# The fourth weight buffer lent to expert rows through the middle of the program, weights fetched one unit at a time into three, expert slots placed inside the first top-k and inside tile 0's layer norm, keys copied by ScalarE

## The chip, the core and the metric

One NeuronCore of one Trainium2 chip runs the program. The metric is the time of one execution on the device in microseconds (us). Below, PE is TensorE, DVE is VectorE, ACT is ScalarE, POOL is GpSimd and SP is SyncE. PEld is TensorE's loading of weights. MB are 10^6 bytes; a transfer of 1024 KB is 1.05 MB.

## What is computed

Two transformer blocks, one after the other, on 256 tokens of width 2048, all in fp32. The first block is attention (two kinds of heads) and a layer of experts, which looks up 128 pairs of rows for each token; the second is two layers of hybrid attention. Cut to what matters:

```python
# block 1
h = rms_norm(x); proj = h @ w_in                      # 8 groups of 4 heads: "fox" and "mla" in turn
x = x + (attention(...) * sigmoid(gates)) @ w_out
h2 = rms_norm(x)
q = h2 @ w_peer_q                                     # 8 expert heads
# each head: top 16 of 128 scores twice, top 16 of their 256 sums -> 16 expert ids, softmax weights w
x = x + sum_k w[k] * gelu(dot(h2, peer_u[id_k])) * peer_v[id_k]     # 8*16 = 128 ids for every token
# block 2, two layers
proj = x @ w_in_2[l]; y = [diff_attention, dilated_attention, conv] * silu(gates)
x = layer_norm(ALPHA * x + y @ w_out_2[l])
```

## The kernel before

**Tiles and passes.** The 256 tokens are two tiles (t = 0, 1) of 128 tokens, one token to a partition. PE runs these passes one after the other (`PASSES`): ("a",0) block 1's attention of tile 0, ("e",0) the expert queries of tile 0, ("a",1), ("e",1) the same for tile 1, then ("b",0,0) and ("b",1,0), both layers of block 2 for tile 0, then ("b",0,1) and ("b",1,1), the same for tile 1.

**Weights.** Every pass streams its weights in *units* of 128 x 2048 fp32, 1.05 MB each (8 KB to a partition), in the order of `STREAM`. They go into `ring`, which has RING = 4 buffers. SP issues them; before each it waits until PE has used the unit that lay there. In the passes ("a",1), ("b",0,0) and ("b",1,0), from the row that `PAIRED` gives on, two neighbouring units lie side by side in memory (`place`, `in_pairs`) and come as one transfer of 2.1 MB (16 KB to a partition) into two neighbouring buffers, once both are free (`FETCHES`, L1098 the wait, L1106 the pair, L1108 and L1101 the single ones). PE takes a unit in `units` (L1495, projections) or `out_units` (L1535) and its kin.

**Expert rows.** For each tile 128 *slots* gather one row of `peer_u` for every token, and 128 more one row of `peer_v`: 512 gathers n = 0 to 511 of 1.05 MB each, issued by POOL in that order (`gather`, L1049, an indirect DMA). Each has its buffer in `BUF[n]`: buffers 0 to 5 are `rows` (buffer 5 holds the top-k's work area during ("e",0)), buffer 6 (= NB) is a row of `hrow`, open for 24 <= n < 228 and n >= 256. A gather waits until DVE has used what lay there (`row_used`). DVE works a slot in `slot()`: for a u row the dot product with the normed input (L408), for a v row the weighted addition into `x_sb` (L415). Slots lie in DVE's program at fixed places: `stage(m)` says how many belong to a stage, `mix(f)` works them up to the share f. The numbers of slots are in `EMIX` (expert passes), `MIX1` (block 1) and `MIX2` (block 2).

**What sets the order around the change.** Each engine runs its own list in order. DVE's top-k of ("e",t) is `choose` (L736 to L800), one call for each of four scores i, with EMIX[t][1+i] slots behind it. The layer norm at the end of ("b",0,0) is `layer_end`: `layer_stats` (L619 to L624, ends in a signal to ACT), `layer_rs` (L629, waits for ACT's square root L1450), then the four scalings L994, for which PE's next pass waits (L1507). `take_kT` (L543) copies transposed keys from PSUM to SBUF on DVE; L711 does it for the rotary part. SP starts the weights of ("b",0,1) only once 508 of the 512 slots are used, and PE starts that pass once all 512 are (`x_final`, L837).

## Time and profile before

| what | us |
|---|---|
| median of 3 runs (3172.92 to 3176.2) | 3173.63 |
| the profiled execution, its own time | 3173.82 |
| its span (first to last instruction) | 3172.0 |
| PE busy in it | 2524.1 (80%) |
| DVE busy | 1926.6 (61%) |
| POOL busy | 1035.2 (33%) |
| ACT busy | 530.9 (17%) |
| moved by DMA | 1193.55 MB |

The span is cut into 40 slices of 79.3 us on the page. It has three parts. Up to about 530 us PE works on tile 0 alone with weights alone; from there to about 2590 us all 512 gathers run beside the weights of four passes; behind that the last two passes run with weights alone. A digit of the DMA line is the busy share of the 16 DMA engines, the line under it is what they moved. What lies around the span in the profiled execution is 1.8 us.

### The profile page before, as it was taken

How to read it: one execution, taken by the hardware profiler on the slowest of the kernel's cores; microseconds unless marked ns; L12 is line 12 of the kernel's file. 1: busy time of each engine (PE TensorE's matmuls, PEld its weight loads, DVE VectorE, ACT ScalarE, POOL GpSimd, SP SyncE). 2: the span in 40 equal slices, each digit the busy share in tenths (PEclk: the TensorE clock that was granted, in tenths of full speed). 3: DMA queues.
4: the chain of work that ended last, by engine and by line, in shares of the span. 5: the costliest groups of instructions: out<-in, count | busy, mean ns of one | idle time of the engine just before them, and what ended most of it. 6: DMA issues, size and time to landing. Idle time of an engine off the chain costs nothing.

```text
span 3172.0 us, 20545 instructions
## 1 busy us (share of the span) xinstructions
PE 2524.1 (80%) x6976; PEld 1227.4 (39%) x6976; DVE 1926.6 (61%) x2991; ACT 530.9 (17%) x1370; POOL 1035.2 (33%) x649
## 2 busy tenths in 40 slices
PE   8999999937667668586879675566786579999998
PEld 4444444413333234233435332222543234444443
DVE  1656545877576667666895656665676653442544
ACT  3222122111102101011104201011410001111111
POOL 0000000345353444443343434433453424400710
PEclk9999999968879878788999887788888889999999
DMA  9888888999999999999999999999999999988887
GB/s 342 294 305 293 292 287 314 406 422 423 424 423 424 424 421 424 423 413 421 418 421 424 422 425 424 422 405 424 424 423 423 424 359 323 313 290 298 282 290 243
DMA packets 152425, 1193.55 MB, mean 376 GB/s; under 512 B 16568, under 2 KB 20296, under 8 KB 23552
## 3 DMA queue, kind: packets, MB, share of 16 engines
q1 hardware_dynamic: 73328, 644.12, 53.9%
q0 software_dynamic: 74192, 538.86, 40.9%
q10 hardware_dynamic: 4800, 9.25, 0.8%
q8 instruction: 56, 0.92, 0.1%
q14 instruction: 49, 0.40, 0.0%
HBM read 1190.07 MB, written 2.10 MB: 376 GB/s over the span
## 4 chain that ended last, share of the span: by engine, by line
DMA 40%; PE 38%; DVE 13%; POOL 5%; issue 3%; ACTq 1%; ACT 1%; DVEq 0%; SPq 0%
PE psP L1495 26%; DMA rows<-in_peer_u,tk 19%; DMA rows<-in_peer_v,tk 15%; PE psO L1535 6%; POOL rows L1049 4%; DVE rows L408 4%; DMA hrow<-in_peer_v,tk 3%; DVE x_sb L415 3%; DMA ring<-in_w 1%; PE psO L1551 1%; DMA hrow<-in_peer_u,tk 1%; PE psO L1871 1%; PE psX L1619 1%; POOL hrow L1049 1%; ACTq L1303 1%
## 5 line engine op out<-in xcount | busy, mean ns | idle before, releaser
L1495 PE MATMUL psP<-ring,hT 128*128 128x512 f32 x3584 | 1656.7, 619 | 140.8 <-DMA ring<-in_w 127.3
L1495 PEld LDWEIGHTS psP<-ring,hT 128*128 128x128 f32 x3584 | 699.2, 199 | 1012.2 <-issue 890.6
L1049 POOL DMA_INDIRECT rows<-in_peer_u,tk x222 | 375.7, 1692 | 996.4 <-DVEq L810 513.9
L415 DVE SCALAR_TENSOR_TENSOR x_sb<-rows,tk,x_sb 128x2048 f32<-128x2048 f32 x223 | 524.3, 2351 | 232.3 <-DMA rows<-in_peer_v,tk 212.9
L408 DVE CUSTOM_DVE_ANT_0 rows<-rows,hrow 128x2048 f32<-128x2048 f32 x222 | 504.3, 2291 | 228.0 <-DMA rows<-in_peer_u,tk 223.6
L1049 POOL DMA_INDIRECT rows<-in_peer_v,tk x223 | 390.4, 1751 | 474.8 <-DVE x_sb L415 393.9
L1535 PE MATMUL psO<-ring,work 128*128 128x512 f32 x832 | 390.8, 625 | 42.8 <-issue 27.4
L432 DVE STREAM_TRANSPOSE work<-work 32x128 f32<-32x128 f32 (+2 forms) x864 | 271.1, 314 | 150.7 <-ACT work L1368 83.2
L1535 PEld LDWEIGHTS psO<-ring,work 128*128 128x128 f32 x832 | 164.9, 203 | 241.0 <-issue 232.3
L1495 PE MATMUL psP<-ring,work 128*128 128x512 f32 (+1 forms) x288 | 122.4, 579 | 22.6 <-DMA ring<-in_w 22.1
L1181 ACT ACTIVATE work<-work,small 128x256 f32<-128x256 f32 (+1 forms) x128 | 56.6, 443 | 430.8 <-DVEq L529 430.8
L1657 PE MATMUL psX<-kst,work 128*128 128x128 f32 x68 | 16.0, 380 | 136.6 <-DVEq L557 124.6
L408 DVE CUSTOM_DVE_ANT_0 hrow<-hrow 128x2048 f32<-128x2048 f32 x34 | 77.9, 2290 | 49.5 <-DMA hrow<-in_peer_u,tk 48.7
L415 DVE SCALAR_TENSOR_TENSOR x_sb<-hrow,tk,x_sb 128x2048 f32<-128x2048 f32 x33 | 77.6, 2351 | 42.7 <-DMA hrow<-in_peer_v,tk 40.2
L1062 POOL COPY work<-work 128x120 f32<-128x120 f32 x2 | 0.6, 281 | 301.3 <-ACT work L1399 301.3
L1049 POOL DMA_INDIRECT hrow<-in_peer_u,tk x34 | 60.8, 1787 | 103.0 <-DVE tk L408 81.5
L1495 PEld LDWEIGHTS psP<-ring,work 128*128 128x128 f32 x288 | 57.2, 202 | 83.9 <-issue 81.3
L1049 POOL DMA_INDIRECT hrow<-in_peer_v,tk x33 | 60.0, 1818 | 88.9 <-DVE x_sb L415 71.6
L1551 PE MATMUL psO<-ring,work 128*128 128x512 f32 x176 | 80.7, 617 | 6.1 <-DMA ring<-in_w 4.8
L1350 ACT ACTIVATE work<-kst,cols 128x128 f32<-128x128 f32 x248 | 76.0, 388 | 44.1 <-PE psO L1871 44.1
L1068 POOL TENSOR_TENSOR work<-work 128x512 f32<-128x512 f32 x60 | 76.2, 1271 | 4.7
L1871 PEld LDWEIGHTS psO<-work 128*128 128x128 f32 x496 | 63.2, 200 | 25.1 <-issue 14.3
(374 smaller groups left out, 1674.9 us busy)
## 6 DMA issues: line engine op xcount, KB each, us to landing
ring<-in_w SPq DMA_DIRECT2D x334, 1024.0 KB, 5.3
ring<-in_w SPq DMA_DIRECT2D x119, 2048.0 KB
...
rows<-in_gate_bias SPq DMA_DIRECT2D x1, 2048.0 KB, 12.5
...
```

Source lines behind the costliest of these rows:

```text
L408: V.tensor_tensor_reduce(out=row_buf(n), in0=row_buf(n), in1=hrow[:, t, :], scale=1.0, scalar=0.0, op0=ALU.mult, op1=ALU.add, accum_out=do ...
L415: V.scalar_tensor_tensor(out=x_sb[:, t, :], in0=row_buf(n), scalar=dots[t][:, k:k + 1], in1=x_sb[:, t, :], op0=ALU.mult, op1=ALU.add).then ...
L432: own.add(V.transpose(dst[b_:b_ + 32, :, a_:a_ + 32], src[a_:a_ + 32, :, b_:b_ + 32]))
L1049: pool.indirect_dma_start(out=row_buf(n), out_offset=None, in_=a["peer_u" if s < SLOTS else "peer_v"], in_offset=bass.IndirectOffsetOnAxis ...
L1068: own.link(T(cacc, cacc, csq, ALU.add))
L1181: ins = A(W4[:, j, :], W4[:, j, :], ACT.Exp, bias=negm[:, 4 * u + j:4 * u + j + 1], accum_out=lsum[:, 4 * u + j:4 * u + j + 1])
L1303: act.dma_start(lnc, a["log_count"][:, :, P:S]).then_inc(bias_in, 16)
L1350: ins = A(diag[n % 2][:, c, :], ident, ACT.Copy, scale=col("conv_w", (l * CC + c) * TAPS + k))
L1495: last = MM(psP[:, c % 2, 0:wide], src[:, kk, :], w[:, k, :], start=(kk == 0 and not begun), stop=(kk == 4 * nu - 1))
L1535: last = MM(psO[:, d, :], src[:, k, :], w[:, d, :], start=(bool(first) and k == 0), stop=(k == 3 and d >= ends))
L1551: last = MM(psO[:, d, :], src[:, k, :], w[:, k, :], start=False, stop=(k == 3))
L1871: last = MM(psO[:, 0, P * m:P * (m + 1)], diag[n % 2][:, m, :], convh[:, m, k:k + P], start=(k == 0 and m == 0), stop=(k == TAPS - 1 and m ...
```

## The change

- **Buffers.** From the first unit of ("a",1) to the last of ("b",1,0), weights go into buffers 0 to 2 of `ring` alone. Buffer 3 becomes row buffer 8 (`NB + 2`) for gathers 12 <= n <= 506; its first gather waits until PE has used the last unit in it (`LENT`), and the first unit of ("b",0,1) (`BACK`) waits until the last such row is used. Row buffer 6 opens at n = 12 in place of 24. Row buffer 7 (`NB + 1`), a free part of `kv`, holds rows for 262 <= n < 384.
- **Weights singly.** `PAIRED`, `FETCHES`, `place` and `in_pairs` go; every unit is a transfer of its own, and the host's layout is plain.
- **Slots.** `EMIX[0]` is [0,1,4,4,4] and was [0,1,3,5,3], `MIX1[0]` is 10 and was 11. In `choose` of tile 0 with i > 0, half of the stage's slots are worked ahead of the second top-16. In `layer_end` of ("b",0,0) the last `mix(1.0)` stands between `layer_stats` and `layer_rs`; it stood ahead of `layer_stats`.
- **Keys.** `take_kT`, and the rotary part for the groups that PE turns, move from DVE to ACT, right behind ACT's copy of the queries.

```diff
-EMIX = [[0, 1, 3, 5, 3], [10, 6, 6, 6, 0]]
+EMIX = [[0, 1, 4, 4, 4], [10, 6, 6, 6, 0]]
-MIX1 = [11, 28, 21, 35, 21, 34, 20, 33, 25]
+MIX1 = [10, 28, 21, 35, 21, 34, 20, 33, 25]
...
-    return list(range(NB - 1)) + ([NB - 1] if n >= NB + sum(EMIX[0]) else []) + ([NB] if 24 <= n < 228 or n >= 256 else [])
+    return list(range(NB - 1)) + ([NB - 1] if n >= NB + sum(EMIX[0]) else []) + ([NB] if 12 <= n < 228 or n >= 256 else []) + \
+        ([NB + 1] if 2 * SLOTS + 6 <= n < 3 * SLOTS else []) + ([NB + 2] if 12 <= n <= 4 * SLOTS - 6 else [])
...
-PAIRED = {("a", 1): 24, ("b", 0, 0): 8, ("b", 1, 0): 8}
...
+MIDDLE = [("a", 1), ("e", 1), ("b", 0, 0), ("b", 1, 0)]
+FIRST_MIDDLE = [_u for _u, _s in enumerate(STREAM) if _s[0] in MIDDLE][0]
+LAST_MIDDLE = [_u for _u, _s in enumerate(STREAM) if _s[0] == ("b", 0, 1)][0]
+PLACE = []
+for _u in range(len(STREAM)):
+    _few = FIRST_MIDDLE <= _u < LAST_MIDDLE
+    PLACE.append(min(range(RING - 1 if _few else RING), key=lambda s: max([w for w in range(_u) if PLACE[w] == s], default=s - RING)))
...
+            if b == NB + 2:
+                return ring[:, RING - 1, :]
+            if b == NB + 1:
+                return kv[:, 3072:5120]
...
+                    if t == 0 and i:
+                        mix(0.5)
                     best = gates[t][:, 32 * i:32 * (i + 1)]
...
                 if r == 1:
                     add_out(t, ALPHA, 0.92)
-                    mix(1.0)
                     layer_end(l, t, r)
...
             def layer_end(l, t, r):
                 layer_stats(t, r)
+                if r == 1:
+                    mix(1.0)
...
+                if BUF[n] == NB + 2 and NB + 2 not in BUF[:n]:
+                    _, _, _, was, reached = STREAM[LENT]
+                    pool.wait_ge({"proj": proj_ready, "used": unit_used, "bank": bank_done}[was], reached)
...
+                if u == BACK:
+                    sp.wait_ge(row_used, LAST_LENT + 1)
...
+            def take_kT(kind, t, i, l):
+
+                act.wait_ge(qkT_done, seen["qkT"])
+                gain = {"fox": "fk_g", "mla": "mk_g"}.get(kind)
+                dst, src = key_parts(kind, i, l, t)[-1], v3(psX[:, 1, :], P)
+                (A(dst, src, ACT.Copy, scale=col(gain)) if gain else A(dst, src, ACT.Copy)).then_inc(kT_ready, 1)
```

The change numbers its lines anew, so an instruction that stays carries another line behind it (L408 becomes L400, L787 becomes L766, L994 becomes L974). On SP, the weights of ("a",1) from its first row to its last, before:

```order
L1108 DMA ring<-in_w 128x2048 x8
L1108 DMA ring<-in_w 128x1280
L1108 DMA ring<-in_w 128x2048 x17
L1108 DMA ring<-in_w 128x1024
L1106 DMA ring<-in_w 128x4096 x15
L1108 DMA ring<-in_w 128x2048
L1108 DMA ring<-in_w 128x1024
L1106 DMA ring<-in_w 128x4096 x15
L1108 DMA ring<-in_w 128x2048
L1108 DMA ring<-in_w 128x1024
L1106 DMA ring<-in_w 128x4096 x15
L1108 DMA ring<-in_w 128x2048
L1108 DMA ring<-in_w 128x1024
L1106 DMA ring<-in_w 128x4096 x7
```

and now:

```order
L1084 DMA ring<-in_w 128x2048 x8
L1084 DMA ring<-in_w 128x1280
L1084 DMA ring<-in_w 128x2048 x17
L1084 DMA ring<-in_w 128x1024
L1084 DMA ring<-in_w 128x2048 x31
L1084 DMA ring<-in_w 128x1024
L1084 DMA ring<-in_w 128x2048 x31
L1084 DMA ring<-in_w 128x1024
L1084 DMA ring<-in_w 128x2048 x31
L1084 DMA ring<-in_w 128x1024
L1084 DMA ring<-in_w 128x2048 x14
```

The 128x4096 transfers, two units in one, are gone; 128x2048 ones stand for them. From ("b",0,0) to ("b",1,0) the same happens to 67 more pairs. On DVE, in the top-k of tile 0 (`choose`, i = 2), before, from the sums of the two halves to the second search for positions:

```order
L782 CAST rows<-rows 128x64
L787 TENSOR_TENSOR rows<-rows 128x512
L736 MAX tk<-rows 128x8 x2
L738 MAX_INDEX rows<-tk,rows 128x8 x2
L740 MATCH_REPLACE rows<-tk,rows 128x256 x2
L742 MAX tk<-rows 128x8 x2
L744 MAX_INDEX rows<-tk,rows 128x8 x2
```

and now, with two slots (an `ISA` row to 128x2048 with its 128x1 row is one slot):

```order
L761 CAST rows<-rows 128x64
L766 TENSOR_TENSOR rows<-rows 128x512
L400 ISA rows,tk<-rows,hrow 128x2048
L400 ISA tk 128x1
L400 ISA rows,tk<-rows,hrow 128x2048
L400 ISA tk 128x1
L715 MAX tk<-rows 128x8 x2
L717 MAX_INDEX rows<-tk,rows 128x8 x2
L719 MATCH_REPLACE rows<-tk,rows 128x256 x2
L721 MAX tk<-rows 128x8 x2
L723 MAX_INDEX rows<-tk,rows 128x8 x2
```

Behind the stage stand two slots then, where five stood. On DVE, at the end of ("b",0,0), before, from the addition of the fourth part of the output to the scalings that PE waits for:

```order
L579 SCALAR_TENSOR_TENSOR x_sb<-x_sb,psO 128x512
L581 TENSOR_REDUCE small<-x_sb 128x1
L408 ISA rows,tk<-rows,hrow 128x2048
L408 ISA tk 128x1
L619 TENSOR_SCALAR small<-small 128x1
L620 TENSOR_TENSOR small<-small 128x1
L621 TENSOR_TENSOR small<-small 128x1
L622 TENSOR_SCALAR small<-small 128x1
L624 SCALAR_TENSOR_TENSOR small<-small 128x1
L629 RECIPROCAL small<-small 128x1
L994 TENSOR_SCALAR x_sb<-x_sb,small 128x512 x4
```

and now:

```order
L564 SCALAR_TENSOR_TENSOR x_sb<-x_sb,psO 128x512
L566 TENSOR_REDUCE small<-x_sb 128x1
L604 TENSOR_SCALAR small<-small 128x1
L605 TENSOR_TENSOR small<-small 128x1
L606 TENSOR_TENSOR small<-small 128x1
L607 TENSOR_SCALAR small<-small 128x1
L609 SCALAR_TENSOR_TENSOR small<-small 128x1
L400 ISA ring,tk<-ring,hrow 128x2048
L400 ISA tk 128x1
L614 RECIPROCAL small<-small 128x1
L974 TENSOR_SCALAR x_sb<-x_sb,small 128x512 x4
```

The last slot stands behind the statistics, where DVE waits for ACT's square root, and its row lies in `ring`.

## Rows read from the trace of the kernel before

**Rows 1.** Page, the span in 40 slices.
```profile
PE   8999999937667668586879675566786579999998
DMA  9888888999999999999999999999999999988887
GB/s 342 294 305 293 292 287 314 406 422 423 424 423 424 424 421 424 423 413 421 418 421 424 422 425 424 422 405 424 424 423 423 424 359 323 313 290 298 282 290 243
```

**Rows 2.** Windows: length, PE, PEld, DVE, ACT, POOL busy, PEclk, DMA share, GB/s.
```profile
580.00:595.00 15.00, 15.00 (x36) 6.65 (x35) 14.50 (x19) 1.17 (x3) 6.80 (x4) 1.00 0.95 338
1355.00:1365.00 10.00, 9.68 (x23) 3.79 (x21) 9.47 (x5) 2.08 (x8) 5.54 (x3) 1.00 0.93 338
2100.00:2110.00 10.00, 9.70 (x24) 4.93 (x25) 9.57 (x5) 4.49 (x13) 6.79 (x3) 0.78 0.73 280
```

**Rows 3.** DMA of 600 to 720: packets and bytes; queue, packets, MB, share of 16 engines.
```profile
DMA packets 6939, 50.62 MB, mean 422 GB/s; under 512 B 761, under 2 KB 761, under 8 KB 762
...
q1 hardware_dynamic: 2381, 17.37, 34.7%
```

**Rows 4.** DMA of 1700 to 2060, the same.
```profile
DMA packets 17207, 152.53 MB, mean 424 GB/s; under 512 B 1899, under 2 KB 1899, under 8 KB 1899
...
q1 hardware_dynamic: 3704, 54.13, 35.5%
```

**Rows 5.** DMA of 720 to 1340 and, below the dots, of 2120 to 2560.
```profile
DMA packets 30061, 262.43 MB, mean 423 GB/s; under 512 B 3349, under 2 KB 3349, under 8 KB 3733
...
DMA packets 20997, 186.48 MB, mean 424 GB/s; under 512 B 2338, under 2 KB 2338, under 8 KB 2338
```

**Rows 6.** DMA of 1345 to 1350, gathers alone.
```profile
DMA packets 290, 2.11 MB, mean 423 GB/s; under 512 B 32, under 2 KB 32, under 8 KB 32
```

**Rows 7.** Page part 6, the paired fetches.
```profile
ring<-in_w SPq DMA_DIRECT2D x119, 2048.0 KB
```

**Rows 8.** Queues of 626 to 638 and, below the dots, of 1824 to 1832.
```profile
q0 software_dynamic: 356, 2.57, 51.6%
q1 hardware_dynamic: 348, 2.48, 49.7%
...
q1 hardware_dynamic: 142, 2.08, 61.1%
q0 software_dynamic: 177, 1.29, 38.9%
```

**Rows 9.** Timeline of the first top-k: start, us, instruction [idle before <-releaser].
```profile
560.92 2.29 DVE L408 CUSTOM_DVE_ANT_0 rows<-rows,hrow 128x2048 f32<-128x2048 f32 x1 [0.19 <-DVE tk L800]
...
587.29 2.75 POOL L1049 DMA_INDIRECT rows<-in_peer_u,tk  x1 [17.60 <-DVE tk L408]
```

**Rows 10.** Timeline, pass ("a",1), around 1350.
```profile
1331.38 4.84 DVE L415 SCALAR_TENSOR_TENSOR x_sb<-rows,tk,x_sb 128x2048 f32<-128x2048 f32 x2 [2.58 <-DMA rows<-in_peer_v,tk]
...
1345.61 3.75 PE L1603 MATMUL psX<-work,kst 16*128 16x512 f32 x4 [16.68 <-DVE work L706]
...
1356.23 2.35 DVE L415 SCALAR_TENSOR_TENSOR x_sb<-rows,tk,x_sb 128x2048 f32<-128x2048 f32 x1 [0.21 <-DVE small L528]
```

**Rows 11.** Timeline, the norm behind ("b",0,0).
```profile
2093.06 2.29 DVE L408 CUSTOM_DVE_ANT_0 rows<-rows,hrow 128x2048 f32<-128x2048 f32 x1
...
2096.42 0.29 ACT L1450 ACTIVATE small<-small 128x1 f32<-128x1 f32 x1 [3.31 <-DVEq L625]
...
2097.55 1.97 PE L1507 MATMUL psX<-kst,x_sb 128*128 128x128 f32 x8 [22.25 <-DVE x_sb L994]
...
2099.98 4.82 DVE L415 SCALAR_TENSOR_TENSOR x_sb<-rows,tk,x_sb 128x2048 f32<-128x2048 f32 x2
```

**Rows 12.** Instructions of line L543: duration min/median/max, first and last start.
```profile
L543 DVE TENSOR_SCALAR work<-psX,cols x8: 743/746/747, 715.9 to 1434.6; 128x512 f32<-128x512 f32 x8
L543 DVE COPY kv<-psX x6: 684/688/692, 1684.8 to 2470.4; 128x512 f32<-128x512 f32 x6
```

**Rows 13.** Timeline, PE at the turn to ("b",0,1).
```profile
2576.50 7.03 PE L1551 MATMUL psO<-ring,work 128*128 128x512 f32 x16
2591.74 2.94 PE L1507 MATMUL psX<-kst,x_sb 128*128 128x128 f32 x12 [8.21 <-DVEq L837]
```

More of the change, by code:

```diff
@@ L142 @@
             STREAM.append((("b", 1, 0), len(_order) - 4 + _d, UNIT, "bank", _ended["bank"]))
[L145 to L169 removed]
+MIDDLE = [("a", 1), ("e", 1), ("b", 0, 0), ("b", 1, 0)]
[5 more added lines that the diff above has]
+    PLACE.append(min(range(RING - 1 if _few else RING), key=lambda s: max([w for w in range(_u) if PLACE[w] == s], default=s - RING)))
+BEFORE = [max([w for w in range(u) if PLACE[w] == PLACE[u]], default=None) for u in range(len(STREAM))]
+ARRIVE = [(PLACE[u], 16 * PLACE[:u + 1].count(PLACE[u])) for u in range(len(STREAM))]
+LENT = [u for u in range(FIRST_MIDDLE) if PLACE[u] == RING - 1][-1]
+BACK = [u for u in range(LAST_MIDDLE, len(STREAM)) if PLACE[u] == RING - 1][0]
 class Count:
@@ L348, in build @@
         arrived = [sem(f"unit_arrived{i}") for i in range(RING)]
-        row_in = [sem(f"row_in{b}") for b in range(NB + 1)]
+        row_in = [sem(f"row_in{b}") for b in range(NB + 3)]
         N_IN = 4
@@ L934, in layer2 @@
                         dve.sem_inc(conv_dve, 1)
-                    if t == 0:
-                        take_kT(kind, t, i, l)
-                    elif g < 2:
+                    if t == 1 and g < 2:
                         turn_k(kind, i, l, g)
@@ L1090, in _ @@
             sp.dma_start(x_sb[:, 0, D // 2:D], a["x"][:, 0, D // 2:D]).then_inc(x_in, 16)
-            for u, many in FETCHES:
-                p, row, n, how, count = STREAM[u]
+            for u, (p, row, n, how, count) in enumerate(STREAM):
                 if (p, row) == (("b", 0, 1), 0):
                     sp.wait_ge(row_used, 4 * SLOTS - 4)
-                for old in range(u - RING, u - RING + many):
-                    if old >= 0:
-                        _, _, _, was, reached = STREAM[old]
-                        sp.wait_ge({"proj": proj_ready, "used": unit_used, "bank": bank_done}[was], reached)
-                s = u % RING
-                if p[0] == "e":
-                    sp.dma_start(ring[:, s, 0:n], a["wq"][row]).then_inc(arrived[s], 16)
-                else:
-                    block, half = place(p, row)
-                    src = a["w1"][block] if p[0] == "a" else a["w2"][p[1], block]
-                    if many == 2:
-                        sp.dma_start(ring[:, s:s + 2, :].rearrange("p a d -> p (a d)"), src).then_inc(arrived[s], 16)
-                    else:
-                        sp.dma_start(ring[:, s, 0:n], src[:, UNIT * half:UNIT * half + n]).then_inc(arrived[s], 16)
+                if BEFORE[u] is not None:
+                    _, _, _, was, reached = STREAM[BEFORE[u]]
+                    sp.wait_ge({"proj": proj_ready, "used": unit_used, "bank": bank_done}[was], reached)
+                if u == BACK:
+                    sp.wait_ge(row_used, LAST_LENT + 1)
+                s = PLACE[u]
+                src = a["w1"][row] if p[0] == "a" else a["wq"][row] if p[0] == "e" else a["w2"][p[1], row]
+                sp.dma_start(ring[:, s, 0:n], src[:, 0:n]).then_inc(arrived[s], 16)
                 if u == 8:
@@ L1284, in layer1 @@
                         A(qrT, v3(psX[:, 0, 0:256], P), ACT.Copy).then_inc(qT_ready, 1)
+                        A(rope_parts(i, t)[-1], v3(psX[:, 1, 0:256], P), ACT.Copy).then_inc(kT_ready, 1)
                     exps(S0, t, 0)
@@ L1479, in unit @@
                 pe.wait_ge(arrived[s], reached)
-                return ring[:, u % RING, :]
+                return ring[:, PLACE[u], :]
             def begin(key):
```

39 lines of the change are left out of this document (6 added, 33 removed).

## The prediction

> **What bounds the kernel now.** I read the slices of the page first, then windows, then the DMA queues by stretch, then the timeline at three holes. In the slices [rows 1] PE is full up to slice 7 and from slice 34 on, while DMA moves about 300 GB/s: there PE's matmuls are the bound, and the weights only follow. From slice 8 to slice 32 PE has room in most slices, but DMA stands at 9 and moves 413 to 425 GB/s: that is the highest rate that the trace shows for long, so there the bytes are the bound. All 512 gathers and the weights of four passes, whose sum the change leaves alone, must pass before the last two passes can start. At that turn PE sits idle for 8.21 us until the last slot is in [rows 13]. So the end moves by two things: the **rate** at which the middle moves its bytes, and the **holes** in which neither queue has work. Work of DVE, ACT or POOL in the middle counts only where it makes or fills a hole.
>
> The holes: 15 us at 338 GB/s, 10 us at 338 and 10 us at 280 [rows 2]. The rate between holes, over three stretches with paired weights, is (152.53 + 262.43 + 186.48) MB in 1420 us = 423.5 GB/s [rows 4, 5]. Against it the holes lose 15 x 85.5/423.5 = 3.0 us, 10 x 85.5/423.5 = 2.0 us and 10 x 143.5/423.5 = 3.4 us: 8.4 us in all, the most that more buffers can give.
>
> **Weights singly: a loss.** 119 pairs of 2.1 MB [rows 7], 249.6 MB, become 238 single transfers. From 600 to 720 all weights of before are single too, beside the same gathers, and DMA is full: 50.62 MB in 120 us = 421.8 GB/s [rows 3], 0.40% under the paired stretches. Paired weights flow at 54.13 MB in 360 us [rows 4], so 249.6 MB of them fill 1660 us. 1660 x 0.0040 = **6.6 us** lost. From below: gathers alone, which have runs of 8 KB as well, reach 423 GB/s [rows 6], 0.12% under, 2.0 us. From above: a paired MB takes 0.355 x 360/54.13 = 2.361 us of the 16 engines, a single one 0.347 x 120/17.37 = 2.397 us [rows 3, 4]; 0.036 x 249.6 = 9.0 us. I take 6.6, since rows 3 is the same mixture that the whole middle will be.
>
> The Trainium skill (DMA: Bandwidth & Descriptors, "Anatomy of one DMA") gives each DMA a fixed 2.0 us beside its bytes. Were that exposed, an estimate from this page is 119 x 2.0 = 238 us more, some 3410 us. Rows 3 speak against it: with several transfers in flight single units run at 421.8 GB/s.
>
> **Hole 1, the first top-k: closes.** DVE works three slots from 560.92, then searches; POOL's next gather is at 587.29, after 17.60 us of waiting for DVE [rows 9]. By 580 what was in flight has landed in the five row buffers, and the weights alone run at the pace of PE, which is busy throughout [rows 2]. The change puts two slots into the middle of each `choose`, some 10 us ahead of its end, and opens two more row buffers from n = 12. The gathers behind slots 5 and 6, and 12 and 13 in the new buffers, go out before 587, so some 4 MB of rows are waiting through 580 to 595. Gain **3.0 us**, at least 2.5. The gather n = 12 has two new waits, for PE's transposes of tile 1 and for the lent buffer; all later gathers are queued behind it on POOL. Both are over by about 579, and 12 is due later than 580, so they cost nothing. One slot more (2.3 us of DVE) stands in the top-k instead of the first stage of ("a",1): DMA is full beside it, nothing.
>
> **Holes 2 and 3: mostly close.** The sum of buffers does not grow here: 4 for weights and 7 for rows become 3 and 8. Yet in both holes the engine that stalls is waiting for rows first. At 1331.38 DVE waits for a row, and the step that PE waits for, idle for 16.68 us, comes behind its slots [rows 10]; then DVE has nothing to free until 1356.23. At 2093.06 it is the same: the last slots, then the norm, then PE, idle for 22.25 us [rows 11]. With a weight buffer fewer, the ring is full one unit sooner, and the rows alone get the rate one unit (2.5 us) sooner. DVE's step, PE's restart and DVE's next slot come up to 2.5 us sooner, while the buffers run full at the same moment. So 2.5 us of each hole can go, but not more than the hole has: 2.0 and 2.5. Of these I count 1.7 and 2.5, since single units also restart the queue after one freed buffer instead of two; from below nothing, from above 2.0 and 3.4. The u rows from 262 to 383 have a ninth buffer besides, but no hole stands there.
>
> **The slot in the norm.** It ran in 2.3 us ahead of the statistics and now covers ACT's square root, 0.29 us [rows 11], with its two handovers: **0.4 us** off the chain that ends hole 3. If the row is late, ACT is not to blame and nothing is gained: 0 to 0.4.
>
> **Keys by ACT.** 14 copies in the middle, 8 x 0.746 and 6 x 0.688 us [rows 12], leave DVE, some 10 us of its work and its waits for PE's transposes. ACT is busy for 17% of the span and takes them behind the queries' copy, so PE's scores can start up to 0.7 us later. What hides both is the DMA bound; without that cover, it is DVE's 10 us that would come back as a gain. I count 0, from 1 us lost to 1 us gained. The one in tile 0, PE's stretch, has a unit of matmuls in front of the step that needs it: 0. SP has 119 issues more and only waits otherwise: 0. The new wait ahead of ("b",0,1) is for at most 507 used slots, and SP waits for 508 there anyway: 0.
>
> **Sum**, against the profiled execution's own 3173.8 us: + 6.6 - 3.0 - 1.7 - 2.5 - 0.4 = - 1.0, so 3172.8; the median of the runs is 0.2 us lower, and I say **3172.5**.
>
> **Rivals.**
>
> *Faster: single units cost little.* If the 0.4% of rows 3 comes from the mixture at that place and not from the single units, the loss is 2.0 us, and if all holes close, with 1 us from the keys, the time is 3173.8 + 2.0 - 8.4 - 0.4 - 1.0 = 3166. For it: gathers alone at 423 [rows 6]. Against it: the share of the engines per MB [rows 3, 4], which names the single transfers themselves.
>
> *Same, worse: the sum of buffers decides.* Holes 2 and 3 stay, since eleven buffers are eleven: 3173.8 + 6.6 - 3.0 - 0.4 = 3177. For it: both queues are empty in the holes. Against it: DVE's wait for a row ahead of them.
>
> *Slower: PE is last at the turn.* While both queues have work, single units get 2.48 of 5.05 MB, 49%, and paired ones 2.08 of 3.37 MB, 62% [rows 8]. A unit then takes 1.05 x 12/2.48 = 5.1 us in place of 1.05 x 8/2.08 = 4.0. The Trainium skill (DMA: Bandwidth & Descriptors, "Queues, rings and completion order") says that each engine goes round its queues packet by packet; by that rule a queue with packets twice as long gets more, and the trace agrees. At the end of ("b",1,0) PE has 8.2 us to spare, counted from the end of its last matmuls, 2583.53, to 2591.74 [rows 13]. Some 13 units lie in the last group; 1.1 us more for each is 14 us, 6 over what is spare. With holes 2 and 3 left open: 3177 + 6 = 3183. It decides from the point where PE's last matmul of ("b",1,0) ends after the last slot. Against it: rows that come sooner leave the weights alone sooner, since the bytes are the same.
>
> **How the numbers follow.** This kernel's measurement can tell about 0.2%, 6.3 us, from no change: 3167.3 to 3180.0 is "same". My forecast (3168 to 3176) has 0.42, the buffers' sum (about 3177) 0.12, the cheap single units with all holes shut (3163 to 3167) 0.31, PE last at the turn (3180 to 3186) 0.15. The bounds by themselves, 2.0 to 9.0 lost, 2.5 to 8.8 won and 1 either way, reach from 3166 to 3181. I take 3164 to 3181, which leaves out the far ends of both rivals.
>
> **What would show it.** Right: windows of the middle at 421.5 to 422.3 GB/s with single units; 580 to 595 at over 415; the holes near 1350 and 2100 shorter by 2 us each; PE idle at the turn for 5 us or more; the last two passes as long as now, some 580 us from PE's first transposes to the end. The forecast is wrong if the middle keeps 423.5 GB/s, if new holes appear in which PE waits for weights while row buffers are full, or if PE's idle time at the turn is gone.

## The result, and the profile after

The changed kernel takes **3184.09 us** (median of 8 runs, 3183.11 to 3186.04) beside 3174.54 us for the kernel before (8 runs on the same chip, 3172.92 to 3177.89 and one of 3863.05, which the ratio leaves out): ratio 1.0028, 95% interval [1.0019, 1.0037]. It is slower by some 9 us; 0.28% is more than the 0.2% that was called the limit of the measurement, and the lower end of the interval is just under it. Its profiled execution took 3184.11 us (span 3182.3), 10.3 us more than that of before.

The slices of the page, to be laid beside [rows 1]:

```profile
PE   8999999857667568486879666466776579999998
...
DMA  9888888999999999999999999999999989888886
GB/s 338 290 305 292 295 286 313 410 422 421 421 422 421 422 421 422 421 420 419 415 421 421 422 421 422 422 412 422 421 421 421 421 341 324 315 287 298 282 290 243
```

The shape is that of before, but where [rows 1] had 422 to 425 GB/s, there is now 420 to 422, nearly everywhere. The same stretch as [rows 4], 1700 to 2060, of the changed kernel (packets and bytes; queue, packets, MB, share of 16 engines):

```profile
DMA packets 20828, 151.71 MB, mean 421 GB/s; under 512 B 2316, under 2 KB 2316, under 8 KB 2316
...
q1 hardware_dynamic: 7322, 53.28, 35.6%
```

The weights' packets have doubled (3704 before), and a MB of them takes 0.356 x 360 / 53.28 = 2.405 us of the 16 engines, where a paired one took 2.361.

The holes, in windows of the changed kernel (length; PE, PEld, DVE, ACT, POOL busy; PEclk, DMA share, GB/s), to be laid beside [rows 2]:

```profile
580.00:595.00 15.00, 12.13 (x32) 5.41 (x31) 14.26 (x33) 2.31 (x7) 5.56 (x4) 1.00 0.99 395
620.00:630.00 10.00, 10.00 (x21) 4.25 (x20) 9.78 (x11) 0.31 (x1) 7.25 (x3) 0.86 0.92 363
1355.00:1365.00 10.00, 10.00 (x30) 5.46 (x30) 7.58 (x7) 2.08 (x8) 2.28 (x1) 0.92 1.01 419
1560.00:1565.00 5.00, 5.00 (x13) 2.28 (x12) 4.79 (x3) 0.00 (x0) 4.39 (x3) 1.00 0.97 385
2105.00:2115.00 10.00, 10.00 (x26) 4.59 (x25) 9.57 (x5) 3.38 (x10) 7.46 (x4) 0.87 0.87 338
```

Against this kernel's own 421.4 GB/s they lose 0.9, 1.4, 0.1, 0.4 and 2.0 us, 4.8 in all; before it was 8.4. The hole near 1350 is gone, the first is a third of what it was, the one near 2100 lost 1.4 us, and two new ones stand at 620 and at 1560.

The turn, to be laid beside [rows 13]. PE in the changed kernel (start, us, instruction [idle before <-releaser]):

```profile
2591.92 5.40 PE L1537 MATMUL psO<-ring,work 128*128 128x512 f32 x8 [1.93 <-DMA ring<-in_w]
2602.39 2.87 PE L1493 MATMUL psX<-kst,x_sb 128*128 128x128 f32 x12 [5.07 <-DVEq L818]
```

PE still waits for DVE's last slot, for 5.07 us, so PE is not last. But the turn is 10.65 us later than before. What DVE does ahead of it:

```profile
2581.03 7.33 DVE L407 SCALAR_TENSOR_TENSOR x_sb<-rows,tk,x_sb 128x2048 f32<-128x2048 f32 x3 [0.76 <-DMA rows<-in_peer_v,tk]
2590.05 2.35 DVE L407 SCALAR_TENSOR_TENSOR x_sb<-rows,tk,x_sb 128x2048 f32<-128x2048 f32 x1 [1.69 <-DMA rows<-in_peer_v,tk]
2595.01 2.35 DVE L407 SCALAR_TENSOR_TENSOR x_sb<-hrow,tk,x_sb 128x2048 f32<-128x2048 f32 x1 [2.60 <-DMA hrow<-in_peer_v,tk]
2599.93 2.35 DVE L407 SCALAR_TENSOR_TENSOR x_sb<-rows,tk,x_sb 128x2048 f32<-128x2048 f32 x1 [2.57 <-DMA rows<-in_peer_v,tk]
```

The last three rows come 4.96 and 4.92 us apart, though a row's 1.05 MB take 2.5 us at 421 GB/s. And this is what the DMA queues move while DVE waits, 2590 to 2595:

```profile
DMA packets 291, 2.12 MB, mean 424 GB/s; under 512 B 32, under 2 KB 32, under 8 KB 32
...
q1 hardware_dynamic: 282, 2.06, 98.8%
q0 software_dynamic: 9, 0.07, 3.1%
```

The weights of ("b",0,1), which nobody can use yet, have 98.8% of the engines' time; of the rows that all wait for, 9 packets come in 5 us.

Last, the start, long before anything that the change touches. First before, then the changed kernel, the first stretch of PE behind its wait for weights:

```profile
44.40 13.97 PE L1495 MATMUL psP<-ring,hT 128*128 128x512 f32 x32 [2.19 <-DMA ring<-in_w]
```

```profile
44.76 15.67 PE L1481 MATMUL psP<-ring,hT 128*128 128x512 f32 x32 [2.84 <-DMA ring<-in_w]
...
44.00:48.00 4.00, 3.24 (x6) 1.35 (x6) 1.79 (x12) 2.67 (x5) 0.00 (x0) 0.74 1.00 418
```

The same 32 matmuls take 1.70 us more, since the granted clock is 0.74 behind the wait (the mean of time at 1.2 and at 2.4 GHz), where before had 1.00 throughout. With the longer wait the first gather goes out at 533.57 us and not at 531.51.

So for the two profiled executions, at the turn: **start + 2.1; rate + 8.2; holes - 3.6; last rows + 2.9** (DVE's waits for the last rows, 1.69 + 2.60 + 2.57 against 1.36 + 2.61 us) make + 9.6 of + 10.65; the remaining 1.1 us I cannot place (small holes of some 0.4 us, of which each kernel has one or two, are not counted). Behind the turn nothing changed (579.9 us to the end of the span, 580.3 before). The rate term takes 0.50%, the mean of several kernels; the windows of the changed kernel alone (420.93 beside 423.13 GB/s, 0.52%) give 8.6, so the single terms are good to about half a us. How the rate term comes about is told with the first experiments.

### The profile page after: what moved, and what is told of

Read it like the earlier page. It is cut to its first block, busy times and chain, and to the rows that moved or that the text cites. A ratio compares the mean times of both kernels' runs of the same rounds, so it can differ in the third digit from the quotient of the medians.

```text
span 3182.3 us, 20547 instructions
## 1 busy us (share of the span) xinstructions
PE 2497.7 (78%) x6976; PEld 1200.5 (38%) x6976; DVE 1916.4 (60%) x2971; ACT 540.0 (17%) x1390; POOL 925.8 (29%) x649
## 4 chain that ended last, share of the span: by engine, by line
DMA 41%; PE 38%; DVE 13%; POOL 5%; issue 3%; ACT 0%; DVEq 0%; ACTq 0%; POOLq 0%
PE psP L1481 26%; DMA rows<-in_peer_v,tk 10%; DMA rows<-in_peer_u,tk 10%; DMA hrow<-in_peer_u,tk 7%; PE psO L1521 6%; DMA hrow<-in_peer_v,tk 6%; DMA ring<-in_peer_v,tk 5%; POOL rows L1032 4%; DVE rows L400 3%; DVE x_sb L407 3%; DMA ring<-in_peer_u,tk 2%; PE psO L1537 1%; PE psO L1857 1%; PE psX L1605 1%; PE psX L1633 1%
## 5 line engine op out<-in xcount | busy, mean ns | idle before, releaser
L1481 PEld LDWEIGHTS psP<-ring,hT 128*128 128x128 f32 x3584 | 683.1, 196 | 1044.5 <-issue 803.9
L407 DVE SCALAR_TENSOR_TENSOR x_sb<-rows,tk,x_sb 128x2048 f32<-128x2048 f32 x197 | 463.2, 2351 | 225.7 <-DMA rows<-in_peer_v,tk 213.4
L1032 POOL DMA_INDIRECT rows<-in_peer_u,tk x182 | 269.1, 1478 | 957.2 <-DVEq L791 516.3
L400 DVE CUSTOM_DVE_ANT_0 rows<-rows,hrow 128x2048 f32<-128x2048 f32 x182 | 413.9, 2291 | 193.5 <-DMA rows<-in_peer_u,tk 190.1
L1032 POOL DMA_INDIRECT rows<-in_peer_v,tk x197 | 308.2, 1565 | 492.8 <-DVE x_sb L407 421.7
L407 DVE SCALAR_TENSOR_TENSOR x_sb<-ring,tk,x_sb 128x2048 f32<-128x2048 f32 x31 | 72.9, 2351 | 41.0 <-DMA ring<-in_peer_v,tk 39.3
L400 DVE CUSTOM_DVE_ANT_0 hrow<-hrow 128x2048 f32<-128x2048 f32 x30 | 68.7, 2291 | 35.4 <-DMA hrow<-in_peer_u,tk 35.2
L400 DVE CUSTOM_DVE_ANT_0 ring<-ring,hrow 128x2048 f32<-128x2048 f32 x30 | 68.7, 2291 | 32.5 <-DMA ring<-in_peer_u,tk 31.8
L407 DVE SCALAR_TENSOR_TENSOR x_sb<-hrow,tk,x_sb 128x2048 f32<-128x2048 f32 x28 | 65.8, 2352 | 34.5 <-DMA hrow<-in_peer_v,tk 33.2
L1643 PEld LDWEIGHTS psX<-kst,work 128*128 128x128 f32 x68 | 10.6, 190 | 200.4 <-DVEq L542 178.3
```

Source lines behind the costliest of these rows:

```text
L400: V.tensor_tensor_reduce(out=row_buf(n), in0=row_buf(n), in1=hrow[:, t, :], scale=1.0, scalar=0.0, op0=ALU.mult, op1=ALU.add, accum_out=do ...
L407: V.scalar_tensor_tensor(out=x_sb[:, t, :], in0=row_buf(n), scalar=dots[t][:, k:k + 1], in1=x_sb[:, t, :], op0=ALU.mult, op1=ALU.add).then ...
L1032: pool.indirect_dma_start(out=row_buf(n), out_offset=None, in_=a["peer_u" if s < SLOTS else "peer_v"], in_offset=bass.IndirectOffsetOnAxis ...
L1481: last = MM(psP[:, c % 2, 0:wide], src[:, kk, :], w[:, k, :], start=(kk == 0 and not begun), stop=(kk == 4 * nu - 1))
```

## The experiments

All were timed in 5 rounds beside the kernel before, in three sets. "Gather" is the start of the first gather, "turn" that of PE's first transposes for ("b",0,1), both from the one profiled execution; "middle" is the time between, free of what happened at the start. The rate is over six windows without holes (760:920, 960:1140, 1400:1640, 1740:2040, 2120:2300, 2360:2560).

| kernel | median us | ratio to before, 95% | gather | turn | middle | rate GB/s |
|---|---|---|---|---|---|---|
| before | 3174.5 to 3176.5 | | 531.5 | 2591.7 | 2060.2 | 423.1 |
| changed | 3184.09 | 1.0028 [1.0019, 1.0037] | 533.6 | 2602.4 | 2068.8 | 420.9 |
| e1_singles | 3183.93 | 1.0027 [1.0017, 1.0037] | 531.7 | 2601.4 | 2069.8 | 421.1 |
| e2_unlent | 3183.56 | 1.0028 [1.0017, 1.0039] | 533.4 | 2601.9 | 2068.5 | 421.2 |
| e3_paired_rest | 3173.24 | 0.9993 [0.9984, 1.0002] | 533.7 | 2591.8 | 2058.1 | 423.1 |
| e4_gate511 | 3180.37 | 1.0015 [1.0006, 1.0024] | 534.5 | 2598.4 | 2063.9 | 421.0 |
| e5_before_gate511 | 3171.99 | 0.9987 [0.9977, 0.9996] | 534.1 | 2591.1 | 2057.0 | |
| e6_best | 3165.59 | 0.9966 [0.9952, 0.9980] | 530.0 | 2585.1 | 2055.1 | 423.2 |
| e7_after_bias | 3179.75 | 1.0012 [1.0003, 1.0021] | 528.3 | 2597.9 | 2069.6 | |
| e8_before_bias | 3172.67 | 0.9991 [0.9982, 1.0000] | 530.8 | 2590.2 | 2059.4 | |
| e9_unlent_gate511 | 3180.76 | 1.0011 [1.0002, 1.0020] | 536.1 | 2601.2 | 2065.1 | 421.2 |
| e10_pairs_8k | 3192.10 | 1.0046 [1.0032, 1.0060] | 535.6 | 2610.0 | 2074.4 | 421.1 |
| e11_keys | 3174.97 | 0.9997 [0.9988, 1.0006] | 536.1 | 2595.7 | 2059.6 | 423.0 |
| e12_best_gate510 | 3166.77 | 0.9971 [0.9960, 0.9982] | 529.6 | 2584.4 | 2054.8 | |

Two things meet the eye. Whatever has runs of 16 KB runs at 423.0 to 423.2 GB/s, whatever has not at 420.9 to 421.2. And the gather's start wanders from 531.5 to 536.1 us between kernels that fetch the same things up to there; the four at 528.3 to 530.8 (e6, e7, e8, e12) have one transfer moved, as told below.

### Which part costs: the singles alone

```diff
-PAIRED = {("a", 1): 24, ("b", 0, 0): 8, ("b", 1, 0): 8}
+PAIRED = {("a", 1): 10 ** 6, ("b", 0, 0): 10 ** 6, ("b", 1, 0): 10 ** 6}
```

> The kernel before, with one edit: every unit comes as a transfer of its own (no pairs), in the same four buffers; rows, slots and keys stay. Theory A (the single transfers lower the rate of the full middle from 423.5 to about 421.4 GB/s): windows between holes at 421 to 422 GB/s and a time 7 to 9 us over before, about 3182. Theory B (the lent buffer costs, not the transfers): within 2 us of before, 3174. Theory C (the moved slots and keys cost): also 3174.

Measured: 3183.93 us, + 8.0 us on before, its middle 9.6 us longer. This one part of the change costs as much as the whole. The holes of before are all there, and larger: windows of 340, 315 and 297 GB/s over 15, 10 and 15 us are 9.8 us in place of 8.4. With its 0.47% of rate (421.12 beside 423.13 GB/s) over 1660 us, 7.9 us, that makes 9.3. So single units, which ask for one freed buffer and not for two, did not shorten the holes.

### Which part costs: the rest of the change, with pairs

```diff
-EMIX = [[0, 1, 3, 5, 3], [10, 6, 6, 6, 0]]
+EMIX = [[0, 1, 4, 4, 4], [10, 6, 6, 6, 0]]
...
-    return list(range(NB - 1)) + ([NB - 1] if n >= NB + sum(EMIX[0]) else []) + ([NB] if 24 <= n < 228 or n >= 256 else [])
+    return list(range(NB - 1)) + ([NB - 1] if n >= NB + sum(EMIX[0]) else []) + ([NB] if 12 <= n < 228 or n >= 256 else []) + \
+        ([NB + 1] if 2 * SLOTS + 6 <= n < 3 * SLOTS else [])
...
+                    if t == 0 and i:
+                        mix(0.5)
```

With it go `MIX1`, the slot in the norm and the keys by ACT, as in the change; pairs and four weight buffers stay.

> The kernel before with all of the change but the two edits on weights: pairs and four weight buffers stay, no row buffer 8; slots in the first top-k and in the norm, keys by ACT, row buffer 6 from n = 12 and row buffer 7 in kv as changed. Theory A: 3 us under before, about 3171, since the hole of the first top-k closes and the rate is the paired one, 423.5 GB/s. Theory C (slots or keys cost): over before by several us.

Measured: 3173.24 us, 2.7 us under before (the interval just takes in no change), middle 2.1 us shorter. Its windows at the three holes of [rows 2]:

```profile
580.00:595.00 15.00, 14.25 (x34) 5.71 (x32) 14.26 (x33) 2.31 (x7) 4.62 (x3) 1.00 1.01 421
1355.00:1365.00 10.00, 8.87 (x21) 3.46 (x19) 9.47 (x5) 2.08 (x8) 6.16 (x3) 1.00 0.95 352
2100.00:2110.00 10.00, 10.00 (x24) 4.51 (x23) 9.57 (x5) 3.15 (x9) 7.69 (x4) 0.83 0.72 274
```

The first hole closes altogether (3.0 to 0.1 us), as forecast; the others stay (1.7 and 3.5 us): slots and two row buffers don't reach them. The slot in the norm does shorten its chain: from the start of ACT's last read of its sum, ahead of the statistics, to PE's transposes it is 4.63 us in before (2092.92 to 2097.55) and 4.33 in e3 (2091.87 to 2096.20). With the hole at 3.5 us in place of 3.4, none of this is seen in the bytes.

### Is lending worth anything

The changed kernel, single units in all four ring buffers and no row buffer among them:

```diff
-        ([NB + 1] if 2 * SLOTS + 6 <= n < 3 * SLOTS else []) + ([NB + 2] if 12 <= n <= 4 * SLOTS - 6 else [])
+        ([NB + 1] if 2 * SLOTS + 6 <= n < 3 * SLOTS else [])
...
-    _few = FIRST_MIDDLE <= _u < LAST_MIDDLE
+    _few = False
```

> The changed kernel without the lending: weights singly, but in all four buffers throughout, row buffer 8 gone; slots, keys and the two other row buffers as changed. Theory A: the rate stays at 421.4 GB/s, so 8 us of loss stay; less 3 us for the hole in the first top-k, so about 3179; it is then about 4 us under the changed kernel, whose last rows come late at the turn with eight rows in flight. Theory B: it is back at 3171 to 3174. Theory C: it stays at 3184.

Measured: 3183.56 us, the same as the changed kernel, and the same middle (2068.5 and 2068.8 us). Theory A, with 3179, is wrong here; theory C gave this number, but e3 has shown that slots and keys cost nothing. The windows of e2:

```profile
580.00:595.00 15.00, 14.17 (x36) 6.16 (x35) 14.26 (x33) 2.32 (x7) 4.61 (x3) 1.00 1.01 419
620.00:630.00 10.00, 8.73 (x21) 3.69 (x20) 9.78 (x11) 0.31 (x1) 7.29 (x4) 1.00 1.01 421
1360.00:1370.00 10.00, 10.00 (x24) 4.26 (x23) 9.44 (x6) 2.08 (x8) 5.15 (x2) 1.00 0.98 369
2105.00:2120.00 15.00, 14.21 (x34) 6.80 (x34) 14.37 (x9) 5.16 (x15) 10.39 (x5) 0.80 0.82 310
```

This shows where the gain of lending went. Against e2 it takes 1.2 us off the hole near 1360, 2.0 off the one near 2110 (4.0 to 2.0) and 1.4 at 1150 (361 GB/s over 10 us in e2, 421 in the changed kernel). But with a weight buffer fewer, 0.9 us stay at 580, where DVE searches, no row buffer comes free and weights alone must keep the queue busy. The two other kernels that lend show it too (over 575 to 595 e4_gate511 has 403 GB/s, 0.9 us, and e7_after_bias 399, 1.1 us), e2 and e3 don't. The changed kernel's profile has 1.4 us more at 620 and 0.4 at 1560. The hole at 620 is not a price of lending: e4 and e7 run at 419 GB/s from 620 to 630. That leaves 1.9 us won, and 2.9 with three smaller holes of e2 that the changed kernel has not (383, 398 and 393 GB/s over the 5 us from 935, 955 and 1170, 1.0 us). At the turn DVE waits for the last two rows in e2, 1.38 + 2.61 us, just as in before, e1 and e3 (1.38 + 2.62 in both); in the changed kernel it waits for three, 6.9 us. So 2.9 us are lost there, and the two middles are alike.

Single holes wander between executions: near 2100, e8_before_bias, whose middle is the program of before, has 320 GB/s where before has 280, a us less. So I also added up what each 5 us from 545 to 2560 lack of 421.1 GB/s: 4.8, 4.0 and 4.6 us in the kernels that lend (changed, e4, e7), 7.3 and 8.0 in e2 and e9. Lending takes some 3 us of holes away, and with this gate the last rows cost them again. In the changed kernel one row more is still to come in when the next weights flow; e7_after_bias, the other kernel that lends with this gate, waits for three rows too (2.01, 2.61 and 2.57 us). That it comes from eight rows in flight beside three units is my reading; the runs show only that it goes with the lending.

### Is it the number of transfers or the length of the run

The kernel before, its 119 pairs still one transfer each, but the two units lie one behind the other in memory, so a partition's 16 KB come as two runs of 8 KB:

```diff
-    o["w1"] = in_pairs(stream1(i), ODD["a", 1])
+    o["w1"] = stream1(i)
...
-                        sp.dma_start(ring[:, s:s + 2, :].rearrange("p a d -> p (a d)"), src).then_inc(arrived[s], 16)
+                        sp.dma_start(ring[:, s:s + 2, :], src[row:row + 2].rearrange("a p d -> p a d")).then_inc(arrived[s], 16)
```

> The kernel before, with its 119 paired transfers of 2.1 MB, but the units lie in memory one behind the other, so that a partition's 16 KB of a pair are two runs of 8 KB. Number of transfers, waits and buffers are those of before; only the runs are those of single units. Theory P (the length of the run sets the rate): the middle moves 421.3 GB/s as in the changed kernel, the time is 3175.9 + 8.3 = 3184 us. Rival Q (the number of transfers sets it, by what each costs): 423.5 GB/s and 3176 us.

The same window, 760 to 920, of three kernels: before, e1_singles, e10_pairs_8k.

```profile
DMA packets 7719, 67.79 MB, mean 424 GB/s; under 512 B 854, under 2 KB 854, under 8 KB 854
...
q1 hardware_dynamic: 1584, 23.07, 34.0%
```

```profile
DMA packets 9275, 67.47 MB, mean 422 GB/s; under 512 B 1042, under 2 KB 1042, under 8 KB 1042
...
q1 hardware_dynamic: 3173, 23.04, 34.6%
```

```profile
DMA packets 9086, 67.44 MB, mean 421 GB/s; under 512 B 856, under 2 KB 856, under 8 KB 856
...
q1 hardware_dynamic: 3116, 23.95, 35.9%
```

Q falls, P stands: with half the transfers but runs of 8 KB the rate is that of single units (67.44 and 67.47 MB in 160 us, against 67.79), over all windows 421.1 GB/s. The **run of 16 KB per partition** was what the pairs gave; a transfer more or less costs nothing that these windows show. P gave 3184, though, and the kernel took 3192: a second thing came in. Its PE at the turn:

```profile
2595.87 9.44 PE L1550 MATMUL psO<-ring,work 128*128 128x512 f32 x16 [7.37 <-DMA ring<-in_w]
2610.00 2.30 PE L1506 MATMUL psX<-kst,x_sb 128*128 128x128 f32 x9 [4.70 <-DVEq L837]
```

Such a pair needs two free buffers, and its median time to landing is 14.3 us, beside 9.0 for the changed kernel's single units; PE waits 7.37 us for one on the way to the turn (in before for none there). This is like my slower rival, in a kernel that was not the one forecast: PE late, yet still not last (4.70 us idle). So PE's wait there is not what makes e10 longer. Its turn is 8.6 us later than that of e1_singles: 3.9 are a later first gather and 4.7 are in the middle, where new holes stand: 338 GB/s from 1660 to 1665, 275 from 1715 to 1720 and 318 from 2310 to 2325, 6.4 us, while the one near 2110 is gone (405 at the least, 4.4 us in e1). PE waits 6.88 us for a unit ahead of the first of these (at 1656.87). Why they open I did not test further.

### What holds back the last rows

One number, in the changed kernel: when SP starts the weights of ("b",0,1).

```diff
-                    sp.wait_ge(row_used, 4 * SLOTS - 4)
+                    sp.wait_ge(row_used, 4 * SLOTS - 1)
```

> The changed kernel with one number changed: SP starts the weights of pass ("b",0,1) when 511 of 512 slots are used, not 508. In the changed kernel DVE waits about 2.6 us for each of the last rows while the weights of the next pass already flow beside them. Theory T (the next pass's weights delay the last rows): the last slot ends up to 8 us sooner, PE then waits some 3 us for its first unit, and the time is 3 to 5 us under the changed kernel, about 3180. Rival (the last rows are late for another reason, as the weights of ("b",1,0) that are still due): the turn stays and PE waits for its first unit, so the time is 2 to 4 us over the changed kernel.

Measured: 3180.37 us, 3.7 us less; the middle is 5.0 us shorter. PE does not wait for its first unit behind the turn, as theory T had it. DVE ahead of the turn, and the queues from 2590 to 2595:

```profile
2587.92 2.35 DVE L407 SCALAR_TENSOR_TENSOR x_sb<-rows,tk,x_sb 128x2048 f32<-128x2048 f32 x1 [1.98 <-DMA rows<-in_peer_v,tk]
2590.99 2.35 DVE L407 SCALAR_TENSOR_TENSOR x_sb<-rows,tk,x_sb 128x2048 f32<-128x2048 f32 x1 [0.72 <-DMA rows<-in_peer_v,tk]
2593.45 2.35 DVE L407 SCALAR_TENSOR_TENSOR x_sb<-hrow,tk,x_sb 128x2048 f32<-128x2048 f32 x1
2595.91 2.35 DVE L407 SCALAR_TENSOR_TENSOR x_sb<-rows,tk,x_sb 128x2048 f32<-128x2048 f32 x1
```

```profile
DMA packets 18, 0.13 MB, mean 26 GB/s; under 512 B 2, under 2 KB 2, under 8 KB 2
```

The waits are gone, with a DMA system that is nearly empty. The numbers fit one engine that lags with its share of the rows. An 8 KB packet takes 2.405 x 0.0082 x 16 = 0.315 us of one engine, so one engine at full pace moves 16 large packets in 5 us (here 18 with 2 small ones), and at half pace 8 (9 with the weights beside). A row gives each engine 128 / 16 = 8 of its runs, 2.5 us alone and 5.0 us if a weight's packet comes after each: the 4.96 us above. The single packets say the same: in e4 the last 17 large packets of the gathers start one after another, 0.31 us apart (2590.19 to 2595.12), and in the changed kernel, from 2588.30 on, 0.62 us apart for most of the way. The trace's queue rows do not name engines, so the lagging engine is inferred. The Trainium skill (DMA: Bandwidth & Descriptors, "Queues, rings and completion order") has each engine take turns between its queues packet by packet, and the same page ("Latency and other measured facts") says that two of the engines, 7 and 15, are usually slower than the others, and ties this to DMAs issued by GpSimd, as the gathers are; the spacing agrees with the first, the count of packets with one slow engine, not two.

The same edit in the kernel before, and in the changed kernel without lending:

> The kernel before, with one number changed: SP starts the weights of (b,0,1) when 511 of the 512 slots are used, and not at 508. Theory T (next pass's weights, once they flow, hold back the last rows): the turn at which PE restarts comes sooner in this kernel too, but by less than the 4.0 us that the same edit gave the changed kernel, since the last rows of before wait for 1.36 and 2.61 us only; 1 to 3 us sooner, so 3173 to 3175 us beside 3175.9 for before on that chip. Rival (the weights of the next pass are what PE waits for at the turn): they come up to 3 slots later, some 7 us, PE restarts no sooner and then waits for them: 3177 to 3180.

Measured: 3171.99 us, 4.0 us less than before, middle 3.2 us shorter: more than the 1 to 3 us expected.

> The changed kernel without lending (single units in four buffers, no row buffer in the ring), with the gate of (b,0,1) at 511. Theory T as it stands (any kernel's last rows are held back by the next weights): some 2 to 4 us less than the 3183.6 us without the gate, so 3180 to 3182, like the 3180.4 of the changed kernel with this gate; lending then wins nothing with either gate. Rival (the tail is a cost of lending, since eight rows in flight share the queue with three units): the gate gives this kernel at most 1 us, 3183 us, and lending is worth 3 us once the gate is late.

Measured: 3180.76 us (ratio 1.0011 in place of 1.0028), middle 3.4 us shorter. The rival falls: the delay of the last rows is in all variants, and none of the three needs lending for it. The gate takes 3.2 and 3.4 us off the middle of before and of e2, 5.0 off that of the changed kernel; the rest, some 1.7 us, goes with the lending and its one row more. With either gate lending wins nothing in the times (e4 1.0015, e9 1.0011); with the late gate its middle is 1.3 us shorter (2063.9 and 2065.1), too little to show there.

### The start

gate_bias, 2.1 MB that DVE first reads at about 105 us, was asked for right ahead of the unit for which PE then waits. It goes five units back:

```diff
                 if u == 8:
                     sp.dma_start(x_sb[:, 1, :], a["x"][:, 1, :]).then_inc(x1_in, 16)
+                if u == 13:
                     sp.dma_start(v3(bgrow, 512), bass.AP(tensor=a["gate_bias"].tensor, offset=1024, ap=[[0, P], [1536, 8], [1, 512]])).then_inc(bgrow_in, 16)
```

> The changed kernel with the same move of gate_bias. Theory K: the wait of 2.84 us goes and with it the low clock, so the 32 matmuls behind take 13.97 us and not 15.67: first gather at 533.57 - 2.84 - 1.70 = 529.0, the same as in the kernel before with this move, and the whole 4.5 us shorter, 1.0018 falling to 1.0014 or so against before: 3180 us. Rival (the later start of the changed kernel comes from elsewhere, the wait and the clock are only beside it): the first gather stays 1.5 to 2 us behind that of the kernel before with the same move.

> The kernel before; only the 2.1 MB of gate_bias for tile 0 are asked for behind unit 13 and not behind unit 8 (DVE needs them at 106 us). PE's wait of 2.19 us at 44.4 us for the unit behind them should go, and the matmuls behind it, which run at full clock in this kernel (13.97 us), have nothing more to win. Theory K (the changed kernel loses 1.7 us at the start to a lower clock behind a longer wait): first gather at 529.3 in place of 531.5, the whole 2.2 us shorter. Rival (the wait only moves to a unit further back, as DMA is full there): no change, 531.5.

Measured: 3179.75 (4.3 us less than the changed kernel) and 3172.67 us (3.3 less than before). The first stretch of PE in e7_after_bias:

```profile
41.18 13.94 PE L1482 MATMUL psP<-ring,hT 128*128 128x512 f32 x32
```

The wait is gone and so is the low clock. And the changed kernel's gather (528.25) is now earlier than that of before with the same move (530.80; there a new wait of 1.17 us stands at 61.7, as its rival had it). Theory K is right on the price and wrong on whose it is. Over all profiles: after waits of 2.19 us (before, e1) the 32 matmuls took 13.97 us; after 2.72, 2.84, 3.06, 3.27, 3.37, 3.38, 3.47 and 4.16 us they took 15.50 to 16.69; without a wait (e6, e7, e8, e12) 13.94. The price does not follow the length of the wait: 15.50 us behind 4.16, 16.69 behind 3.06. Three of the eight slow ones are kernels that do the same as before up to there (e5, e10, e11), the other five have the changes. So the later start needs no cause in the change: the program of before shows it in three of its five profiles. That the change has no share in how often it comes, ten profiles can't show; I count the 2.1 us of the 10.3 between the two profiled executions as chance.

### Keys alone

The kernel before with the keys' copies on ACT; of its edits these two are the ones in block 2, DVE's above the dots and ACT's below:

```diff
-                    if t == 0:
-                        take_kT(kind, t, i, l)
-                    elif g < 2:
+                    if t == 1 and g < 2:
...
                     if t == 0:
                         take_qT()
+                        take_kT(kind, t, i, l)
```

> The kernel before with one edit alone: the keys of the first tile are copied by ACT and not by DVE. My prediction counted 0, between 1 us lost and 1 us gained: 3175 to 3177 us beside 3175.9. If instead the 10 us of work that leave DVE come back in part (the second step of the gain of slots, norm and keys together, which was 2.7 us by the medians), it is 3173 to 3174.

Measured: 3174.97 us, ratio 0.9997 [0.9988, 1.0006]; middle 0.6 us shorter. Nothing, as forecast. In the changed kernel the copies are these, 0.07 to 0.10 us shorter than on DVE [rows 12]:

```profile
L1184 ACT ACTIVATE work<-psX,cols x8: 678/680/681, 706.1 to 1428.4; 128x512 f32<-128x512 f32 x8
L1184 ACT ACTIVATE kv<-psX x6: 592/592/592, 1691.2 to 2469.3; 128x512 f32<-128x512 f32 x6
```

### A version that beats both

e3_paired_rest with the gate at 511 and gate_bias behind unit 13:

> Pairs and four weight buffers as in the kernel before, with the slots in the first top-k and in the norm, keys by ACT and the two further row buffers, the gate of (b,0,1) at 511, gate_bias behind unit 13. The four terms taken from the runs add: 3173.2 for the first part on its own, 1 to 3 us off by the gate (theory T), and 3.4 + 1.7 us off by gate_bias (theory K): 3165 to 3167 beside 3175.9 for before, ratio 0.997. If the terms don't add, since DMA sets the end of the middle and an earlier start only makes its holes longer, it is 3170 or more.

Measured: **3165.59 us**, ratio 0.9966 [0.9952, 0.9980]: 10 us under before and 18 under the changed kernel. The terms add as expected. Its start and its turn:

```profile
42.45 13.94 PE L1499 MATMUL psP<-ring,hT 128*128 128x512 f32 x32
```

```profile
2585.08 2.93 PE L1511 MATMUL psX<-kst,x_sb 128*128 128x128 f32 x12 [5.73 <-DVEq L831]
```

> The fastest kernel so far (pairs, slots, keys by ACT, two more row buffers, gate_bias behind unit 13), with the gate at 510 and not 511. With 511 its DMA was nearly empty ahead of the turn: 279 and 82 GB/s in the last 10 us. Theory T: the weights may start one slot (about 2.5 us) sooner, and whatever of them flows beside the last row delays it; as the queue is empty there, the turn stays within 1 us, and PE waits less for weights behind it: 3164 to 3166 us beside 3165.6. Rival (any overlap costs as much as at 508): 3167 to 3168.

Measured: 3166.77 us, 0.9971 [0.9960, 0.9982], not to be told from 511; middle 0.3 us shorter. The median lies above the 3164 to 3166 of theory T and under the rival's 3167 to 3168. With 510 two slots may still be open when the weights start, with 511 one: by the middle, that second one costs nothing.

## Why the prediction was wrong

Forecast 3172.5 us, range 3164 to 3181, 15% for slower; the time was 3184.1. The largest failed step is the gain from the holes: 7.6 us with the norm, of which 3.6 came. Of hole 1, 0.9 us stays because a weight buffer is gone, hole 3 shrank by 1.4 us and not by 2.5, and 1.8 us of new holes stand at 620 and 1560, of which the 1.4 at 620 are chance. The last rows, 2.9 us, were not in the sum, and the price of single units was 1.6 us too small. Step by step:

- **Holes and rate as what sets the end: right, up to the last rows.** The middle is bound by bytes in every variant and PE was not last in any, but the last rows come late with a DMA system that is nearly empty (e4).
- **Weights singly, + 6.6: mis-sized, + 8.2.** The step that failed compares 600 to 720, single units at 421.8, with a mean of 423.5 over other stretches. Over windows without holes the pair is 423.1 and, in the kernels with single units, 420.9 to 421.2 GB/s: about 0.50% and not 0.40%, of 1660 us. The bound from the share of the engines per MB, 9.0 us, was nearer. The lower bound of 2.0 us, on which the faster rival rests, came from 5 us of gathers [rows 6], in which one packet more or less is 0.4%: it could not tell 421 from 423. The Trainium skill's 2.0 us for each DMA (DMA: Bandwidth & Descriptors, "Anatomy of one DMA"), which the prediction quotes, is given there for DMAs issued by GpSimd, while SP issues the weights; no such cost shows here, with 421.1 GB/s for 238 transfers and for 119 (e1, e10). The reason that I left open (mixture or single units) is the run of 8 KB (e10).
- **Hole 1, - 3.0: mechanism right, gain given back.** Slots in the middle of `choose` close it where four weight buffers stay (e2, e3). In the kernels that lend some 0.9 us stays: I asked what a buffer more brings to rows, but not which hole the fourth weight buffer was covering. The 1.4 us at 620 to 630 are in the changed kernel's profile alone (419 GB/s in e4 and e7), by chance.
- **Hole 2, - 1.7, and hole 3, - 2.5: half right.** Near 1350 1.9 us went, with 0.4 new at 1560; near 2100 1.4 us. "One unit sooner" holds for the sign and not for 2.5 us; that it is the reason, no run separates. The part put on single units, that they restart the queue after one freed buffer, is wrong: with them alone the two holes grew, from 2.0 and 3.4 to 2.5 and 4.4 us (e1).
- **Slot in the norm, - 0.4: right for its chain, not seen in the time.** The chain is 0.3 us shorter in e3 (4.33 beside 4.63 us), the hole behind it is not. **Keys, 0: right** (e11).
- **The last rows, not in the sum: + 2.9.** I took the turn's wait for "the last slot is in" as something that rate and holes alone move, and did not read how the last rows land. [rows 13] showed the wait; DVE's timeline ahead of it in before has the last two rows 4.96 us apart, at 2584.31 and 2589.27, which a row's 2.5 us don't explain.
- **The start, + 2.1, by chance** in this execution; by the medians (9.5 us between the kernels) it weighs less.

Of the signs that the prediction named, PE's idle time at the turn (5.07 us) and the length of the last two passes (579.9 us) came as said; the middle at 421.5 to 422.3 GB/s and 580 to 595 at over 415 did not (420.9 and 395). Of its signs of being wrong, new holes came, at 620 and 1560, though PE was busy all through both.

The sum for the two profiled executions is thus + 8.2 - 3.6 + 2.9 + 2.1 = + 9.6 against - 1.0 forecast. About half of the miss of 10.6 us is in terms that I had, 1.6 us of rate and 4.0 of holes and norm; the other 5.0 us are in two that I had not. The slower rival gave 3183, nearly the time, for a reason that did not hold: PE is idle for 5.07 us at the turn. The rival "the buffers' sum decides" (3177) had the outcome, that lending is worth nothing, but not the reason: holes 2 and 3 did shrink with it, and the last rows, with the 0.9 us at 580, took the gain back.

What stays open: 1.1 us of the middle, why the lent buffer leaves one row more to the end, the hole at 620 in one profile of three, the new holes of e10, and which engine lags.
